# A third place for low parts, one tile for the fourth block's seed and sum, and stored rows in attention's half-head order

### What is the reference?

```python
u = rms_norm(h, pre_norm[l])
proj = jnp.einsum('bsd,de->bse', u, w_in[l])
qa, ka, va, ga, qb, kb, vb, gb, qc, gc = jnp.split(proj, IN_SPLITS, axis=-1)
# A: banded causal, window 128, 6 heads, rotary on q and k, a sink
# B: 6 heads, (window, dilation) = (128,1), (512,4), (2048,16), rotary
# C: 4 heads on 256 memory tokens, no rotary
y = jnp.concatenate([oa * jax.nn.silu(ga), ob * jax.nn.silu(gb), oc * jax.nn.silu(gc)], axis=-1)
y = jnp.einsum('bse,ed->bsd', y, w_out[l])
h = h + rms_norm(y, post_norm[l])
```

### Which lines change?

`out_b` gets a third place, and every claim, store and final wait on it counts by three. The tiles `p5` and `c22` become one, `p5_c22`: the fourth block's sum overwrites the copy that it starts from, so that ScalarE, before it copies the next seed, waits until the block of the group before has been taken, and VectorE's sum has no such wait. Gate, memory queries and y are kept in HBM in another order of tokens: ScalarE and VectorE write them into their tiles by half heads, the stores to HBM split each row of 512 floats into two of 256, and attention's gate loads and y stores become rows of 1024 contiguous floats. The residual x is given a second time on the host in this order, and the output is put back by it. Two pairs of semaphores become one each.

```diff
@@ -91,10 +91,9 @@
         out_a = sb("out_a", [P, 4, CHUNK])
-        out_b = sb("out_b", [P, 2, CHUNK])
+        out_b = sb("out_b", [P, 3, CHUNK])
         turned = sb("turned", [P, CHUNK])
-        p5 = sb("p5", [P, CHUNK])
-        c22 = sb("c22", [P, CHUNK])
+        p5_c22 = sb("p5_c22", [P, CHUNK])
         ps = ctx.enter_context(nc.psum_tensor("p_ps", [P, 6, CHUNK], F32))
...
@@ -197,12 +196,12 @@
 
-            if n >= 2:
-                g, block = B_AT[n - 2]
+            if n >= 3:
+                g, block = B_AT[n - 3]
                 if kind_of(g) == "V":
                     eng.wait_ge(v_turned, V_NO[g, block] + 1)
-                if stored_before(B_AT, n, 2):
-                    eng.wait_ge(b_stored[n % 2], stored_before(B_AT, n, 2))
+                if stored_before(B_AT, n, 3):
+                    eng.wait_ge(b_stored[n % 3], stored_before(B_AT, n, 3))
 
@@ -226,7 +225,7 @@
         def made(g, block):
-            return c22[:] if block == "22" else ps[:, 3 * (g % 2) + BANK_OF[block], :]
+            return p5_c22[:] if block == "22" else ps[:, 3 * (g % 2) + BANK_OF[block], :]
 
@@ -297,13 +296,18 @@
 
+                def by_half(rows, at):
+
+                    half, r4 = at // HALF, at % HALF // CHUNK
+                    return rows[:, half * HALF:(half + 1) * HALF].rearrange("p (s n) -> p s n", s=2)[:, :, r4 * 256:r4 * 256 + 256]
+
                 def rows_to(of, g, block):
 
                     kind, n = PAIRS[g % NP]
                     t, at = int(block[0]) - 1, tokens(g, block)
                     cols = slice(at, at + CHUNK)
                     if kind == "C":
-                        return [(slice(0, P), of[QC + t * P:QC + (t + 1) * P, cols])]
+                        return [(slice(0, P), by_half(of[QC + t * P:QC + (t + 1) * P], at))]
                     if kind == "L":
@@ -317,7 +321,8 @@
                     if kind == "G":
-                        sp.dma_start(sc["gate"][bass.ts(2 * pair + t, P), at:at + CHUNK], src).then_inc(a_stored[n % 4], 16)
+                        sp.dma_start(by_half(sc["gate"][bass.ts(2 * pair + t, P)], at),
+                                     src.rearrange("p (s n) -> p s n", s=2)).then_inc(a_stored[n % 4], 16)
                     elif kind == "V":
@@ -333,13 +338,16 @@
                         for place, dst in rows_to(sc["qk_hi"], g, block):
-                            sp.dma_start(dst, src[place]).then_inc(a_stored[n % 4], 16)
+                            part = src.rearrange("p (s n) -> p s n", s=2) if kind == "C" else src[place]
+                            sp.dma_start(dst, part).then_inc(a_stored[n % 4], 16)
 
                 def store_b(g, block):
                     n = B_NO[g, block]
                     sp.wait_ge(lo_ready, LO_NO[g, block] + 1)
+                    src = out_b[:, n % 3, :]
                     for place, dst in rows_to(sc["qk_lo"], g, block):
-                        sp.dma_start(dst, out_b[place, n % 2, :]).then_inc(b_stored[n % 2], 16)
+                        part = src.rearrange("p (s n) -> p s n", s=2) if kind_of(g) == "C" else src[place]
+                        sp.dma_start(dst, part).then_inc(b_stored[n % 3], 16)
 
...
@@ -447,13 +455,16 @@
                         act.wait_ge(rope_step, 4 * CROSS_NO[g, block] + 4)
-                        src = out_b[:, B_NO[g, block] % 2, :]
+                        src = out_b[:, B_NO[g, block] % 3, :]
                     else:
                         wait_made(act, g, block)
                         src = made(g, block)
                     claim_a(act, n)
-                    if kind == "G":
-                        nc.scalar.activation(out_a[:, n % 4, :], src, ACT.Silu).then_inc(a_ready, 1)
+                    if kind in "GC":
+                        dst = out_a[:, n % 4, :].rearrange("p (s r a) -> p s r a", s=2, a=HD)
+                        src = src.rearrange("p (r s a) -> p s r a", s=2, a=HD)
+                        nc.scalar.activation(dst if kind == "G" else dst.bitcast(F32R), src,
+                                             ACT.Silu if kind == "G" else ACT.Copy).then_inc(a_ready, 1)
                     else:
...
@@ -492,8 +503,8 @@
                             if g >= 1:
-                                act.wait_ge(joined, 2 * g)
-                            nc.scalar.activation(p5[:], ps[:, 3 * (g % 2) + 1, :], ACT.Copy).then_inc(products_copied, 1)
+                                wait_taken(act, g - 1, "22")
+                            nc.scalar.activation(p5_c22[:], ps[:, 3 * (g % 2) + 1, :], ACT.Copy).then_inc(products_copied, 1)
                         high_w(m + 2)
@@ -599,12 +610,15 @@
                     n = B_NO[g, block]
-                    src = out_b[:, n % 2, :]
+                    src = out_b[:, n % 3, :]
                     if block not in ROPE.get(kind_of(g), ()):
                         claim_b(dve, n)
                         src = made(g, block)
-                    nc.vector.tensor_tensor(out_b[:, n % 2, :], src, out_a[:, A_NO[g, block] % 4, :],
-                                            ALU.subtract).then_inc(lo_ready, 1)
+                    dst, high = out_b[:, n % 3, :], out_a[:, A_NO[g, block] % 4, :]
+                    if kind_of(g) == "C":
+                        dst, high = (t.rearrange("p (s r a) -> p s r a", s=2, a=HD) for t in (dst, high))
+                        src = src.rearrange("p (r s a) -> p s r a", s=2, a=HD)
+                    nc.vector.tensor_tensor(dst, src, high, ALU.subtract).then_inc(lo_ready, 1)
 
...
@@ -719,12 +733,10 @@
                         dve.wait_ge(products_copied, 2 * g + 2)
-                        nc.vector.tensor_tensor(ps[:, 3 * (g % 2) + 1, :], c, p5[:], ALU.add).then_inc(joined, 1)
+                        nc.vector.tensor_tensor(ps[:, 3 * (g % 2) + 1, :], c, p5_c22[:], ALU.add).then_inc(joined, 1)
                     else:
                         dve.wait_ge(multiplied, number(g, 4) + 1)
-                        if g:
-                            wait_taken(dve, g - 1, "22")
-                        nc.vector.tensor_tensor(c22[:], c, p5[:], ALU.add).then_inc(joined, 1)
+                        nc.vector.tensor_tensor(p5_c22[:], c, p5_c22[:], ALU.add).then_inc(joined, 1)
 
@@ -848,10 +860,10 @@
                         pe.wait_ge(joined, 2 * g + 2)
-                        src = c22[:]
+                        src = p5_c22[:]
                     else:
                         pe.wait_ge(v_copied, COPY_NO[g, block] + 1)
-                        src = out_b[:, B_NO[g, block] % 2, :]
+                        src = out_b[:, B_NO[g, block] % 3, :]
                     if n >= 2:
...
@@ -1158,14 +1170,8 @@
 
-        rows = of[bass.ds(y_row + h * HD, HD), s * HALF:(s + 1) * HALF]
-        if kind == "C":
-            return rows[:, g * HALF // 2:(g + 1) * HALF // 2]
-        return rows.rearrange("p (r a) -> p r a", a=P)[:, :, g * HD:(g + 1) * HD]
-
-    def halves_of(place):
-
-        return place if kind == "C" else place.rearrange("p (r a) -> p r a", a=HD)
+        at = s * HALF + g * HALF // 2
+        return of[bass.ds(y_row + h * HD, HD), at:at + HALF // 2]
 
@@ -1262,8 +1268,7 @@
             for g in range(2):
-                sp.dma_start(halves_of(gate[g * HD:(g + 1) * HD, s, :]),
-                             stored_half(sc["gate"], h, s, g)).then_inc(gate_loaded[s], 16)
+                sp.dma_start(gate[g * HD:(g + 1) * HD, s, :], stored_half(sc["gate"], h, s, g)).then_inc(gate_loaded[s], 16)
 
@@ -1273,8 +1278,7 @@
             for g in range(2):
-                sp.dma_start(stored_half(sc["y"], h, s, g),
-                             halves_of(gate[g * HD:(g + 1) * HD, s, :])).then_inc(y_stored[s], 16)
+                sp.dma_start(stored_half(sc["y"], h, s, g), gate[g * HD:(g + 1) * HD, s, :]).then_inc(y_stored[s], 16)
 
@@ -1875,7 +1879,7 @@
                 for t in range(2):
-                    sp.dma_start(ahead.xb[:, t, :], io["x"][bass.ts(t, P), :]).then_inc(ahead.x_loaded[t], 16)
+                    sp.dma_start(ahead.xb[:, t, :], io["x_rows"][bass.ts(t, P), :]).then_inc(ahead.x_loaded[t], 16)
                 sp.dma_start(ahead.gain, io["post_gain"].broadcast_to([P, D])).then_inc(ahead.gain_loaded, 16)
...
@@ -2152,12 +2156,12 @@
                     dve.wait_ge(squared, 4 * i + 2 + 2 * t)
-                    nc.vector.tensor_tensor(ss[:, t, 2:3], ss[:, t, 0:1], ss[:, t, 1:2], ALU.add).then_inc(whole, 1)
-                    dve.wait_ge(whole, n + 1)
+                    nc.vector.tensor_tensor(ss[:, t, 2:3], ss[:, t, 0:1], ss[:, t, 1:2], ALU.add).then_inc(whole_inverted, 1)
+                    dve.wait_ge(whole_inverted, 2 * n + 1)
                     nc.vector.tensor_scalar(ss[:, t, 3:4], ss[:, t, 2:3], 1.0 / D, EPS, ALU.mult, ALU.add).then_inc(meaned, 1)
                     dve.wait_ge(rooted, n + 1)
-                    nc.vector.reciprocal(ss[:, t, 5:6], ss[:, t, 4:5]).then_inc(inverted, 1)
-                    dve.wait_ge(inverted, n + 1)
```

(37 more changed lines are left out.)

### Where does the old version spend its time?

How to read it: one execution, slowest core, us unless ns; L and a number is a source line. 1 busy time by engine, 2 the same in 40 slices (tenths; PEclk the granted TensorE clock), 3 DMA queues, 4 the chain that set the end, 5 groups by cost and what they waited for, 6 DMA issues and landing times. The chain is left out here.

```text
span 2191.9 us, 39339 instructions
## 1 busy us (share of the span) xinstructions
PE 2066.0 (94%) x12892; PEld 1727.6 (79%) x12892; DVE 1554.9 (71%) x4410; ACT 1352.7 (62%) x3520; POOL 114.3 (5%) x116
## 2 busy tenths in 40 slices
PE   5999889999999999998899999999999989899998
PEld 4778778888888888887788887887787877688886
DVE  6564574546664574345589989999799978888887
ACT  7354454544554464333699979998699988533333
POOL 1233210000000000001100000000000000000000
PEclk7999999999999999999889989999999999899999
DMA  4565656767477757678877786786789995355543
GB/s 155 158 235 201 200 196 174 234 205 247 153 224 229 213 187 239 213 241 251 196 145 145 134 148 128 134 165 129 154 161 213 222 236 172 105 173 172 164 161 115
DMA packets 431608, 401.40 MB, mean 183 GB/s; under 512 B 203920, under 2 KB 328976, under 8 KB 426560
## 3 DMA queue, kind: packets, MB, share of 16 engines
q1 hardware_dynamic: 422992, 364.80, 62.2%
q0 software_dynamic: 8432, 34.30, 5.1%
HBM read 255.62 MB, written 143.39 MB: 182 GB/s over the span
## 5 line engine op out<-in xcount | busy, mean ns | idle before, releaser
L842 PE MATMUL p_ps<-p_u_hi,p_w_hi 128*128 128x512 f32 x1344 | 537.6, 400 | 37.1 <-DVE p_c L727 19.7
L844 PE MATMUL p_ps<-p_u_hi,p_w_lo 128*128 128x512 f32 x1344 | 528.9, 394 | 0.0
L843 PE MATMUL p_ps<-p_u_lo,p_w_hi 128*128 128x512 f32 x1344 | 528.4, 393 | 0.0
L1617 ACT ACTIVATE probs<-probs,a_stat 128x256 f32<-128x256 f32 (+1 forms) x896 | 433.3, 489 | 57.6 <-DVE a_stat L1451 54.6
L559 DVE TENSOR_TENSOR p_w_lo<-p_w_raw,p_w_hi 128x512 fp32r<-128x512 f32 x336 | 243.5, 725 | 316.8 <-ACT p_w_hi L415 315.1
L415 ACT ACTIVATE p_w_hi<-p_w_raw 128x512 fp32r<-128x512 f32 x336 | 210.9, 628 | 331.3 <-PE p_ps L844 318.3
L842 PEld LDWEIGHTS p_ps<-p_u_hi,p_w_hi 128*128 128x128 f32 x1344 | 256.0, 190 | 96.1 <-issue 25.9
L844 PEld LDWEIGHTS p_ps<-p_u_hi,p_w_lo 128*128 128x128 f32 x1344 | 255.5, 190 | 55.3
L843 PEld LDWEIGHTS p_ps<-p_u_lo,p_w_hi 128*128 128x128 f32 x1344 | 256.4, 191 | 51.1
L1451 DVE CUSTOM_DVE_ANT_0 probs<-a_ps_s,fixed 128x256 f32<-128x256 f32 (+1 forms) x704 | 251.1, 396 | 59.8 <-PE a_ps_s L1350 58.3
L1404 PE MATMUL a_ps_o<-a_pT,a_v 128*64 128x128 f32 x3320 | 258.3, 286 | 29.0 <-ACT a_pT L1641 27.2
(11 more groups left out here) (202 smaller groups left out, 2762.5 us busy)
## 6 DMA issues: line engine op xcount, KB each, us to landing
p_w_raw<-in_w_in SPq DMA_DIRECT2D x156, 256.0 KB, 3.3
p_w_raw<-scratch_w_s SPq DMA_DIRECT2D x144, 256.0 KB, 3.6
scratch_qk_hi<-p_out_a SPq DMA_DIRECT2D x80, 256.0 KB, 3.9
scratch_qk_lo<-p_out_b SPq DMA_DIRECT2D x80, 256.0 KB, 3.7
a_v<-scratch_v SPq DMA_DIRECT2D x40, 512.0 KB, 7.3
scratch_gate<-p_out_a SPq DMA_DIRECT2D x64, 256.0 KB, 3.7
scratch_v<-p_out_a SPq DMA_DIRECT2D x256, 64.0 KB, 2.3
a_gate<-scratch_gate SPq DMA_DIRECT2D x64, 256.0 KB, 6.4
```

What stands on the lines that cost most here:

```text
L842: nc.tensor.matmul(bank, hi, u_hi[j][:, k, :], start=j < 2 and k == 0, stop=False, skip_group_check=True)
L843: nc.tensor.matmul(bank, hi, u_lo[j][:, k, :], start=False, stop=False, skip_group_check=True)
L844: last = nc.tensor.matmul(bank, lo, u_hi[j][:, k, :], start=False, stop=k == KH - 1, skip_group_check=True)
L1617: last = nc.scalar.activation(place, place, ACT.Exp, scale=-1.0, bias=stat[:, s, 0, u.column:u.column + 1], accum_out=stat[:, s, 1, u.colu ...
```

### How long did it take before?

| | |
|---|---|
| median of 3 runs | 2195.44 us (2190.35 to 2199.38) |
| the profiled execution | 2193.93 us, span 2191.9 us |
| mean granted TensorE clock | 0.966 |
| TensorE busy (matmul) | 2066.0 us, 94% |
| VectorE, ScalarE busy | 1554.9 us (71%), 1352.7 us (62%) |
| DMA packets under 512 B | 203920 of 431608 |
| scratch_gate<-p_out_a, a_gate<-scratch_gate, scratch_y<-a_gate | 64 issues each, 256.0 KB, 3.7, 6.4 and 5.3 us to landing |

### Did it help?

The kernel now needs 0.68% less time.

| | before | after |
|---|---|---|
| median | 2191.57 us (8 runs, 2187.66 to 2199.38) | 2177.78 us (8 runs, 2164.78 to 2180.19) |
| ratio | | 0.9932, 95% interval 0.9915 to 0.9948 |
| profiled execution, its span | 2193.93, 2191.9 us | 2177.77, 2175.6 us |
| mean granted TensorE clock | 0.966 | 0.971 |
| DMA packets under 512 B | 203920 | 105616 |

The change is 13.8 us faster by the medians. The same kernel was timed and profiled once more on another occasion, beside new runs of the kernel before: 2173.04 us against 2190.98 us, ratio 0.9927 (0.9902 to 0.9953). Both profiles are read here, because they differ in one place. Where two traces are compared, the same matmul by its number in the order of the trace is taken in both, and "x us earlier" is the difference of the two starts; this difference is also called the lead.

A forecast was written before the change was run, and what follows sets the result against it. The prediction took TensorE to set the end in the projection. Two thirds of some 37 us of stops and lost clock, 25 us, plus 5 us for attention, took 2195 us to 2165 us, range 2145 to 2186 us.

The forecast's parts named there:

- both places of the gain: Projection, 25 us from TensorE's stops and lost clock; attention, 5 us, with what a lighter queue gives elsewhere.
- VectorE's waits for a store hold up the sums that TensorE needs: Projection: VectorE waits 36.1 us in 12 waits for out_b's unlanded stores; the third place should end or shrink most.
- the clock comes back with the stops: Projection: about 11 us of clock lost in three stretches, granted at 0.89 in two and 0.86 in one.
- The sum of stops: Projection: TensorE's stops 12.3 + 6.7 + 7.4 = 26.4 us; with lost clock some 37 us, two thirds counted, 25 us.
- the stop of 7.4 us near the end of the projection: After 930 us, TensorE waits 7.4 us for VectorE's sums at a granted clock of 0.86; counted among the stops.
- a way to no gain at all: Stores held longer than the third place bridges, or ScalarE handing on the stops: about 2192 us; within 0.5% had chance 0.16.
- the three stretches: Projection: two neighbouring stretches of 30 us with 4.8 and 6.7 us of stops, one near the end with 7.4 us.
- the 12.3 us of waits for the fourth block's sum: Projection before 930 us: TensorE's waits for VectorE's sums, 12.3 us, counted in full among the stops.
- The shared tile: Fourth block: moves a wait from VectorE to ScalarE, three slots or more after the block is normally taken; given nothing.
- Attention, 5 us counted: Attention: contiguous gate loads and y stores, one wait of 6.1 us; 5 us counted, including a lighter queue's gain elsewhere.

### Why was the prediction right, and where its sum was not?

The forecast was 2165 us, between 2145 and 2186, faster by over 0.5%. The measured 2177.78 us lies in the range, and the direction and both places of the gain were as forecast. The size was not: 30 us were forecast, 13.8 and 17.9 us were measured on two occasions. **The main cause of the gain is the third place for low parts, which shortens VectorE's waits for unlanded stores in the first third of the projection (36.1 us before 930 us, 6.4 to 13.9 us after), and with them stops of TensorE and the half clock behind them. The second is the order of rows, which shortens one stop in attention.** With the third place and the shared tile alone the kernel took 2177.46 us against 2190.82 us, and on another occasion 2183.28 us against 2190.98 us (the shared tile and the merged semaphores came with the place; no run has the place without them); with the order of rows alone, 2182.82 us against 2190.82 us. In the second profile of the whole change, 15.6 of the 21.0 us by which it ends earlier are there when the projection ends. Below, the lead is the time by which the same matmul starts earlier than in the kernel before.

- **That VectorE's waits for a store hold up the sums that TensorE needs: right.** Before 930 us these waits fell from 36.1 us to 13.9 and 6.4 us in the two profiles of the change, TensorE's 6.7 us stop for the sum in PSUM fell to 2.3 us, and of six profiles of kernels with the third place five had the projection's last matmul 12.0 to 15.6 us earlier, against 0.3 us in both profiles of other kernels with two places. The waits held up something besides sums, which the prediction left out: at 164 us, after 5.3 us of waiting for a store, VectorE made the reciprocal of the norm late, and TensorE stood 3.1 us for the next normalised input, with a clock of 0.89 from 160 to 190 us. With the third place that clock was 1.00, and the lead grew by 6.0 us there in the second profile of the change, against 7.4 us between 236 and 330 us. It grew by 4.4 us there with the order alone and two places as well, so not all of this is the third place's.
- **That the clock comes back with the stops: right in its place.** Between 260 and 320 us the granted clock was 0.89, 0.89 before and 0.95, 1.00 in the second profile of the change. TensorE had stood for 4.8 and 6.7 us in those two stretches. The levels of the trace are 1.2 and 2.4 GHz, so each tenth below one is a fifth of the time at 1.2.
- **The sum of stops, 26.4 us of which two thirds were counted: the step that failed.** Of these 26.4 us, 19.3 us were still there in the first profile of the change and 19.0 us in the second; what else the projection gained came from the clock and from the stop at 164 us. Three things were wrong in the sum. First, the stop of 7.4 us near the end of the projection, with 4 us of lost clock, was counted, but stayed at 7.4 to 7.8 us with three places in every profile: the low part that had waited now ran, and VectorE waited as long at the next claim, one copy further, ahead of the same sum. With five places TensorE no longer stopped for that sum (2.5 us for ScalarE were left near there), the stretch kept the full clock (1.00 against 0.86), and the projection ended 25.1 us earlier. The prediction had named this failure, a store held longer than the third place bridges, but as a way to no gain at all; it holds for one of the three stretches. Secondly, the 12.3 us of waits for the fourth block's sum hold one of 5.2 us at 65 us that is in every profile, with five places too (4.0 to 5.3 us); the first store from out_b is issued at 121 us, so this stop has nothing to do with out_b. Thirdly, the weights took some of it back: TensorE's waits behind weight parts rose from 2.8 us to 3.8 us in one profile and 11.3 us in another.
- **The one profile with 3.4 us.** The first profile of the change gained 3.4 us in the projection and 8.1 us at one stop in attention. It had a stop of TensorE of 9.0 us at 250 us: GpSimd, which sums the weights, had waited 15.8 us for a weight load that the queue issued at 244.1 us, between stores of values. In the other five profiles of kernels with the third place the stop near 240 us took 2.0 to 5.0 us. Ahead of it, at 212 us, ScalarE, which copies values into out_b, had itself waited 3.8 us for the landing of a store from out_b, which neither the kernel before nor the second profile shows. Whether that made this stop longer was not tested.
- **The shared tile: nothing, as forecast.** ScalarE's copy of the seed waited for TensorE alone, 40.7 and 46.3 us in the two profiles of the change, 43.3 us before; no wait for the block of the group before shows. No run has the tile without the third place, so this rests on the waits alone.
- **Attention, 5 us counted: about right in size, for a reason that was only half seen.** The prediction saw the one wait of 6.1 us for a gate. The order alone is worth 7 us by its ratio (3.1 to 11.8 us by the interval 0.9946 to 0.9986 of 2190.82 us). It is one stop, at the last gate of group A, where three loads of queries for group C meet the last stores of y: rows for A's last two heads alone, 2 of 12, gave 8.8 us in the trace at that stop, and 5.3 us by the medians (2185.52 against 2190.82 us). With pieces of 64 floats the gate's load took 11.6 us from issue to landing there, with rows 6.0 us; it was issued in both when the store of the y ahead of it had landed, at almost the same time. A query load ahead of it was issued for 8.18 us with pieces and 0.47 us with rows, but that issue was over before the store landed and did not hold the gate. Part of the gain was the clock behind the stop: 0.86 from 1760 to 1785 us before; in the first profile of the change, with a wait of 0.9 us, it stayed at 1.00, in the second, with 4.5 us, it was 0.93 from 1735 to 1760 us.
- The Trainium skill, page "DMA: Bandwidth & Descriptors", section Specifications, names 512 B as the least transfer for line rate. The pieces of 64 floats are 256 B; the runs agree in direction, since gate load and y store took 6.4 and 5.3 us at the median before and 6.1 and 4.7 us after, but these medians are not where the gain was, which lay in one late load.
- **What stays open.** The third place alone gave 13.4 us on one occasion and 7.7 us on another, on another chip, with intervals that just fail to meet (0.9916 to 0.9951, 0.9953 to 0.9980), though the projection ended 12.0 and 13.2 us earlier. In the two profiles the difference arose in attention: from 1130 to 1300 us the granted clock was 1.00 in the first and 0.96 in the second, from 1300 to 1500 us it was 0.96 in both. An estimate from this: 0.04 of 170 us is 6.8 us, near the 6.3 us by which the two spans differ (2176.6 and 2182.9 us). Ahead of that fall, at 1187 us, TensorE had paused three times for 0.5 to 0.8 us within 5 us, and it pauses in the same way in the first profile, where the clock stayed. With five places the clock was 0.95 and 0.96 in these stretches, and 25.1 us at the end of the projection became 20.6 us at the end of the kernel. Why the clock falls in one execution and not in the other was not tried.
- **How much the order of rows adds to the third place** is known only as 0 to 10 us: 10.2 us by the medians side by side, 0.4 us where each stands beside its own runs of the kernel before (13.8 and 13.4 us), and 2.8 us between the two kernels that have the third place and differ in the rows and the gate's stores (2174.38 and 2177.21 us). At the one stop itself the profiles part more clearly: the lead grew there by 3.1 to 8.1 us in the three with third place and rows, by 0.9 to 1.7 us in the four with more places and the old pieces.

The granted clock in attention, the kernel before (us: span, PE, PEld, DVE, ACT, POOL; then granted clock, DMA share, GB/s):

```profile
1130.00:1300.00 170.00, 163.56 (x1514) 141.33 (x1512) 149.70 (x712) 150.31 (x524) 0.00 (x0) 0.94 0.77 142
1300.00:1500.00 200.00, 192.32 (x1882) 165.64 (x1878) 182.77 (x859) 183.72 (x634) 0.00 (x0) 1.00 0.71 135
```

In the first run with the third place alone:

```profile
1130.00:1300.00 170.00, 163.04 (x1587) 139.52 (x1586) 155.62 (x738) 156.46 (x544) 0.00 (x0) 1.00 0.74 138
1300.00:1500.00 200.00, 192.27 (x1806) 165.98 (x1805) 177.32 (x832) 179.16 (x617) 0.00 (x0) 0.96 0.72 136
```

And in the second run of that kernel:

```profile
1130.00:1300.00 170.00, 163.35 (x1533) 141.14 (x1533) 151.22 (x719) 151.66 (x527) 0.00 (x0) 0.96 0.74 138
1300.00:1500.00 200.00, 192.27 (x1806) 165.90 (x1804) 177.06 (x834) 179.48 (x619) 0.00 (x0) 0.96 0.69 132
```

TensorE's busy time hardly differs, 163.0 to 163.6 us of 170, yet it issued 1587 matmuls there at the full clock and 1514 and 1533 where the clock fell.

### What carries over to other kernels?

In this kernel one more buffer removed a wait where the store was late by less than the time until the next claim of a buffer; where it was late by more, the wait moved to the next claim. So look at how long the engine would go on before it claims again. Before adding up a group of waits, take out those that stand where the cause cannot act yet, such as a stop before the first store. List also what else stands behind such a wait in the waiting engine's order: here it was the norm of the next input, not only the sums. When a few transfers in small pieces meet a burst of loads in one queue, follow the load that the engine waits for from its issue to its landing, and don't take the longest issue for the cause: here the issue of 8.18 us ended before the late load could have started, and the load's own 11.6 us were the delay.

### What was not expected of the hardware?

The issue of one load took 8.16 to 8.65 us in the queue in five profiles, when it stood behind loads and stores in pieces of 64 floats; behind rows of 1024 floats the same load was issued in 0.47 to 0.53 us. Stores of the gate in two runs of 256 floats a row landed in 3.5 to 4.0 us at the median in four profiles, in whole rows of 512 in 3.6 to 4.1 us in six: no cost shows. In attention the same kernel had a granted clock of 1.00 from 1130 to 1300 us in one execution and 0.96 in another, behind the same short pauses of TensorE, and TensorE was busy 163.0 and 163.4 us of 170.
